# The first two modulation parts by column quarters, with six open groups of the first mixer multiplied in between

**Trace summary.** One profiled execution on the slowest core, in us unless ns is written; L12 is line 12 of the kernel. 1 busy time (PEld: TensorE's weight loads), 2 busy tenths in 40 slices (PEclk: granted clock), 3 DMA queues, 4 the chain that ended last, 5 costly groups with the idle time before them and its releaser, 6 DMA issues.

```text
span 2614.0 us, 54085 instructions
## 1 busy us (share of the span) xinstructions
PE 2567.3 (98%) x21414; PEld 2438.5 (93%) x21414; DVE 1691.6 (65%) x2347; ACT 1222.0 (47%) x1667; POOL 49.9 (2%) x98
## 2 busy tenths in 40 slices
PE   5999999999999999999999999999999999999999
PEld 1488889999999999999999999999999999999999
DVE  1388867686666666557655655554766776666667
ACT  1343455554444444446545444444544444444445
POOL 0000000000000000000000000000000000000000
PEclk9899999999999999999999999999999999999999
DMA  9988868466666666554544455555455555555554
GB/s 390 383 322 306 289 210 311 168 204 226 224 226 225 226 224 209 183 192 161 170 145 139 151 176 179 188 178 187 151 187 186 188 187 185 187 186 188 186 186 138
DMA packets 136065, 545.53 MB, mean 209 GB/s; under 512 B 15121, under 2 KB 15377, under 8 KB 123537
## 3 DMA queue, kind: packets, MB, share of 16 engines
q1 hardware_dynamic: 126288, 474.08, 54.1%
q0 software_dynamic: 9216, 67.11, 7.2%
q10 hardware_dynamic: 448, 2.75, 0.3%
HBM read 541.78 MB, written 2.10 MB: 208 GB/s over the span
## 4 chain that ended last, share of the span: by engine, by line
PE 94%; DMA 2%; DVE 2%; ACT 1%; issue 0%; ACTq 0%; DVEq 0%; SPq 0%
PE bank L1797 20%; PE bank L1799 20%; PE bank L1798 20%; PE bank L1943 9%; PE bank L1945 9%; PE bank L1944 9%; PE bank L1833 2%; DMA ada_pre<-in_ada_w 2%; PE bank L1883 1%; PE bank L1854 1%; DVE w_lo L1086 1%; ACT w_hi L540 1%; DMA bf<-in_f_bias 1%; PE bank L1901 1%; PE bank L1893 0%
## 5 line engine op out<-in xcount | busy, mean ns | idle before, releaser
L1086 DVE TENSOR_TENSOR w_lo<-raw,w_hi 128x1024 fp32r<-128x1024 f32 x836 | 1014.5, 1224 | 655.3 <-ACT w_hi L540 654.3
L540 ACT ACTIVATE w_hi<-raw 128x1024 fp32r<-128x1024 f32 x836 | 875.1, 1058 | 869.8 <-PE bank L1799 502.2
L1797 PE MATMUL bank<-h_hi,w_hi 128*128 128x258 f32 (+2 forms) x2832 | 803.4, 284 | 2.4 <-DVE tg L1400 0.8
L1798 PE MATMUL bank<-h_lo,w_hi 128*128 128x258 f32 (+2 forms) x2832 | 797.7, 282 | 0.0
L1799 PE MATMUL bank<-h_hi,w_lo 128*128 128x258 f32 (+2 forms) x2832 | 797.6, 282 | 0.0
L1797 PEld LDWEIGHTS bank<-h_hi,w_hi 128*128 128x128 f32 x2832 | 533.0, 188 | 19.0 <-issue 16.5
L1798 PEld LDWEIGHTS bank<-h_lo,w_hi 128*128 128x128 f32 x2832 | 533.1, 188 | 0.8 <-issue 0.7
L1799 PEld LDWEIGHTS bank<-h_hi,w_lo 128*128 128x128 f32 x2832 | 533.0, 188 | 0.0
L1943 PE MATMUL bank<-hid_hi,w_hi 128*128 128x256 f32 x1280 | 353.9, 276 | 0.0
L1944 PE MATMUL bank<-hid_lo,w_hi 128*128 128x256 f32 x1280 | 353.6, 276 | 0.0
L1945 PE MATMUL bank<-hid_hi,w_lo 128*128 128x256 f32 x1280 | 353.6, 276 | 0.0
(11 more groups left out here) (263 smaller groups left out, 3094.8 us busy)
## 6 DMA issues: line engine op xcount, KB each, us to landing
raw<-in_w_in SPq DMA_DIRECT2D x208, 512.0 KB, 4.3
raw<-in_w_ffn_up SPq DMA_DIRECT2D x176, 512.0 KB, 4.3
ada_raw<-in_ada_w POOLq DMA_DIRECT2D x64, 1024.0 KB, 7.1
raw<-in_w_gate SPq DMA_DIRECT2D x88, 512.0 KB, 4.2
raw<-in_w_up SPq DMA_DIRECT2D x88, 512.0 KB, 3.5
raw<-in_w_down SPq DMA_DIRECT2D x88, 512.0 KB, 4.1
raw<-in_w_ffn_down SPq DMA_DIRECT2D x88, 512.0 KB, 4.4
ada_pre<-in_ada_w SPq DMA_DIRECT2D x32, 1024.0 KB, 8.5
```

The lines of the kernel that those rows point to most:

```text
L540: act.activation(w_hi[:, slot], raw[:, slot], ACT.Copy).then_inc(hi_ready, 1)
L1086: dve.tensor_tensor(w_lo[:, slot], raw[:, slot], fp(w_hi[:, slot]), ALU.subtract).then_inc(lo_ready, 1)
L1797: pe.matmul(dst, wh, x_hi(kt), start=first and k == 0, stop=False)
L1798: pe.matmul(dst, wh, x_lo(kt), start=False, stop=False)
```

**Old kernel.**

| | us |
|---|---|
| median of 3 runs | 2616.19 (2614.68 to 2616.32) |
| profiled execution, span | 2614.0 |
| TensorE busy in it | 2567.3 (98%) |
| VectorE busy | 1691.6 (65%) |
| ScalarE busy | 1222.0 (47%) |

**Reference program.**

```python
c_act = jax.nn.silu(c)
mod = c_act @ ada_w[l] + ada_b[l]                    # [1, 6 * 2048]
sh1, sc1, g1, sh2, sc2, g2 = jnp.split(mod, N_MOD, axis=-1)
h = rms_norm(x, mix_pre_g[l]) * (1.0 + sc1[:, None, :]) + sh1[:, None, :]
y = hybrid_mixer(h, ...)
...
def hybrid_mixer(h, w_in, conv_w, conv_b, conv_ln_g, conv_ln_b, w_out):
    proj = h @ w_in
    q, k, v, a, g = jnp.split(proj, [...], axis=-1)  # 1024 columns each
    attn = moba_attention(heads(q), heads(k), heads(v))
    u = a * jax.nn.sigmoid(g)
    u = causal_depthwise_conv(u, conv_w, conv_b)     # 31 taps
    u = jax.nn.silu(layer_norm(u, conv_ln_g, conv_ln_b))
    return jnp.concatenate([attn, u], axis=-1) @ w_out
```

**Modification.** The host lays out the first two parts as `ada_first`: 32 pieces of 1 MB, in four column quarters, in each quarter four pieces of part 1 and then four of part 0; a piece holds 512 rows of a quarter's 512 columns. A quarter's eight pieces give four k-tiles of `h`. SyncE loads, among the pieces of quarters 1 to 3, the halves of six groups (three of `g`, three of `a`) that belong to the quarter of `h` before; TensorE multiplies them into six open banks. Behind the last piece come the fourth quarter of the six groups and the last two groups whole. The tiles of `ada_pre` and the copied rows move to other memory. Modulation rows and convolution steps that stood among the 32 halves of `a` and `g` are spread anew: 7 rows among the last eight of them and 25 in the first 36 halves of the heads (it was 16 and 16), with up to five convolution steps at a half instead of four. The keep_busy matmuls of the front are gone.

```diff
-ADA_HEADS = ((2, 4, 6, 8, 10), (0, 2, 4, 6, 8, 10), (0, 2, 4, 6, 8), (5, 7, 9, 11))
+ADA_HEADS = (range(9), (0, 1, 2, 4, 6, 8, 10, 11), (0, 1, 2, 4, 6, 8, 9, 10), (5, 7, 9, 11))
+OPEN = 6
+LOAD_AFTER, USE_AFTER = (0, 1, 2, 4, 5, 7), (0, 1, 3, 4, 7)
...
 # SyncE
-            for part in (1, 0):
-                with loop(sp, 4, (pre, 4)) as i:
...
-            with loop(sp, 4, (halves, 8)) as i:
-                a = sp.snap(i + N_A)
-                g = sp.snap(i + N_G)
-                k_tiles(w_in, g)
-                k_tiles(w_in, a)
+            def pre(i):
+                sp.wait_ge(pre_used, i + 1)
+                sp.dma_start(ada_pre[:, i % 4], ada_first[i]).then_inc(pre_loaded[i % 4], 16)
+            def opened(q, g):
+                half(block(w_in, q, (N_A if g % 2 else N_G) + g // 2))
+            for i in range(8):
+                pre(i)
+            for q in range(1, 4):
+                for n in range(8):
+                    pre(8 * q + n)
+                    if n in LOAD_AFTER:
+                        opened(q - 1, LOAD_AFTER.index(n))
+            for g in range(OPEN):
+                opened(3, g)
+            k_tiles(w_in, N_G + 3)
+            k_tiles(w_in, N_A + 3)
...
 # ScalarE
+            def copy_first(q, second):
+                act.wait_ge(pre_used, 4 + 8 * q + 4 + 4 * second)
+                act.activation(rows_pre[:, second], bank[:, B_V if second else B_P, :], ACT.Copy).then_inc(row_copied, 1)
+            def h_quarter(q):
+                act.wait_ge(pre_mod, 2 * q + 2)
+                for kt in range(4 * q, 4 * q + 4):
+                    h_tile(kt, SB, mod[:, 0])
...
+            copy_first(0, 1)
+            h_quarter(0)
+            for q in range(1, 4):
+                for _ in range(3):
+                    convert()
+                copy_first(q, 0)
+                for _ in range(2):
+                    convert()
+                copy_first(q, 1)
+                h_quarter(q)
+                convert()
...
 # VectorE
+            def scale_quarter(q):
+                finish_first(q, 1, B_P)
+                dve.wait_ge(pre_mod, 2 * q + 1)
+                dve.scalar_tensor_tensor(out=coef[:, 0, 4 * q:4 * q + 4], in0=mod[:, 1, 4 * q:4 * q + 4], scalar=1.0,
+                                         in1=g_mix1[:, 4 * q:4 * q + 4], op0=ALU.add, op1=ALU.mult).then_inc(coef_first, 1)
+                if q == 0:
+                    inverse(SEQ)
+                dve.wait_ge(coef_first, q + 1)
+                for kt in range(4 * q, 4 * q + 4):
+                    shift_term(kt)
+            def h_quarter(q):
+                finish_first(q, 0, B_V)
+                for kt in range(4 * q, 4 * q + 4):
+                    h_rest(kt, SB, mod[:, 0])
+            scale_quarter(0)
+            h_quarter(0)
+            for q in range(1, 4):
+                for _ in range(3):
                     convert()
+                scale_quarter(q)
+                for _ in range(2):
+                    convert()
+                h_quarter(q)
+                convert()
...
+            for n in range(8):
+                convert()
+                conv_ops(5)
...
-                    if taken < AT * (CONV_K + 1):
-                        tile, first = taken // (CONV_K + 1), taken % (CONV_K + 1)
-                        conv(tile, first, first + 4)
-                        taken += 4
+                    conv_ops(5 if body < 3 else 4)
...
 # TensorE
-            for n, b in enumerate((B_S, B_P)):
-                for kt in range(KT):
...
-                    elif kt >= KT - 5:
-                        keep_busy(1)
-                turn_rows(n, b)
-            keep_busy(4)
+            def piece(i):
+                q, second, pc = i // 8, i // 4 % 2, i % 4
+                pe.wait_ge(pre_loaded[i % 4], 16 * (i // 4 + 1))
+                if q and pc == 0:
+                    pe.wait_ge(pre_mod, 2 * q - 1 + second)
+                for r in range(4):
+                    kt = 4 * pc + r
+                    mm = pe.matmul(bank[32 * r:32 * r + 32, B_V if second else B_P, :],
+                                   cact[:, kt:kt + 1].to_broadcast([128, 32]), ada_pre[:, i % 4, 512 * r:512 * r + 512],
+                                   start=pc == 0, stop=pc == 3)
+                mm.then_inc(pre_used, 1)
+            def opened(b, q):
+                slot = halves.mod(RING)
+                pe.wait_ge(lo_ready, halves.at(1, RING + 1))
+                pe.wait_ge(h_ready, 4 * q + 4)
+                # 24 matmuls of one half into bank b, both output tiles in one bank
...
+            for n in range(8):
+                piece(n)
+                if n in (1, 2, 3, 4):
+                    if n == 4:
+                        pe.wait_ge(spread_ready, 5)
+                        turn_first(0, 0)
+                    for kt in range(4 * n - 4, 4 * n):
                         channel_sum(kt, SEQ)
+            turn_first(0, 1)
+            for q in range(1, 4):
+                for n in range(8):
+                    piece(8 * q + n)
+                    if n in USE_AFTER:
+                        opened(USE_AFTER.index(n), q - 1)
+                    if n == 3:
+                        turn_first(q, 0)
+                    if n == 7:
+                        turn_first(q, 1)
+                        if q == 1:
+                            pe.wait_ge(root_ready, 1)
+                        opened(5, q - 1)
+            for g in range(OPEN):
+                opened(g, 3)
             ada = 0
-            for body in range(4):
-                for n in range(8):
-                    quarter(n % 4, h1_hi, h1_lo, slice(0, SEQ), ready=(h_ready, 0) if body == 0 else None)
-                    if n % 2:
-                        ada_row(ada, B_N)
-                        ada += 1
+            for n in range(8):
...
+                if n:
+                    ada_row(ada, B_N)
+                    ada += 1
...
+                opened(n // 4, n % 4)
```

More of the change, by code:

```diff
@@ L132, in ds, with build @@
     return bass.ds(start, size)
-def build(nc, tokens, params, conv_taps, f_bias, ada_w, w_in, w_out, w_gate, w_up, w_down, w_in_2, w_f_2,
+def build(nc, tokens, params, conv_taps, f_bias, ada_first, ada_w, w_in, w_out, w_gate, w_up, w_down, w_in_2, w_f_2,
           w_attn_o_2, pool_w_2, w_pool_o_2, w_out_2, w_ffn_up_2, w_ffn_down_2, out):
@@ L177, in build @@
         h_whole_hi, h_whole_lo = rows("h_whole_hi", "hhi", 128, KT), rows("h_whole_lo", "hlo", 128, KT)
-        ada_pre = place("ada_pre", "hhi", 0, [128, 4, D])
+        ada_pre = place("ada_pre", "r3", 0, [128, 4, D])
+        rows_pre = place("rows_pre", "r2", 0, [128, 2, 512])
         y = place("y", "r1", 0, [128, KT, ALL])
@@ L276, in build @@
         pre_used = sem("pre_used")
+        pre_mod = sem("pre_mod")
+        ag_sig, ag_up = sem("ag_sig"), sem("ag_up")
         ada_loaded = [sem(f"ada_loaded{n}") for n in range(ADA_RING)]
@@ L282, in build @@
         mod_ready = sem("mod_ready")
-        coef_ready = sem("coef_ready")
+        coef_ready, coef_first = sem("coef_ready"), sem("coef_first")
         sq_ready = sem("sq_ready")
@@ L379, in _ @@
             sp.dma_start(pcol[:, 0, :], params[:, 0, :]).then_inc(c_loaded, 16)
-            pre = Count()
-            for part in (1, 0):
-                with loop(sp, 4, (pre, 4)) as i:
[L383 to L389, removed]
-            with loop(sp, 4, (halves, 8)) as i:
-                a = sp.snap(i + N_A)
-                g = sp.snap(i + N_G)
-                k_tiles(w_in, g)
-                k_tiles(w_in, a)
+            def pre(i):
[14 more added lines that the diff above has]
+            k_tiles(w_in, N_A + 3)
             with loop(sp, 4, (halves, 12)) as i:
@@ L485, in ada_load @@
                     gp.wait_ge(ada_used, before[-1] + 1)
-                gp.dma_start(ada_raw[:, slot], ada_w[128 * kt:128 * kt + 128, part * D:(part + 1) * D])\
+                gp.dma_start(ada_raw[:, slot], ada_w[128 * kt:128 * kt + 128, (part - 2) * D:(part - 1) * D])\
                   .then_inc(ada_loaded[slot], 16)
@@ L492, in _ @@
                 gp.memset(spread[32 * g:32 * g + 1, :], 1.0).then_inc(spread_ready, 1)
-            gp.wait_ge(ada_sum, 2)
+            gp.wait_ge(ada_sum, 8)
             for a in range(ADA_RING):
@@ L499, in _ @@
             gp.wait_ge(spread_ready, 5)
-            gp.wait_ge(mod_ready, 5)
+            gp.wait_ge(mod_ready, 3)
             gp.memset(acc[:, :], 0.0).then_inc(acc_zero, 1)
@@ L643, in _, with copy_rows @@
             cens = Count()
-            squares(xt, SB)
+            def copy_rows(n, b):
+                act.activation(rows_sb[:, n % 2], bank[:, b, :], ACT.Copy).then_inc(row_copied, 1)
+            def copy_first(q, second):
[5 more added lines that the diff above has]
+                    h_tile(kt, SB, mod[:, 0])
@@ L646, in _ @@
+            for kt in range(12):
+                square(xt, SB, kt)
+            copy_first(0, 0)
+            for kt in range(12, KT):
```

(177 more changed lines are left out.)

**Outcome.** Change in run time: +0.22%.

The changed kernel takes 2621.64 us (2620.72 to 2623.15, 10 runs), the kernel before 2615.92 us (10 runs beside it): a ratio of 1.0022 with a 95% interval of 1.0013 to 1.0031, so 0.2% slower. 2594 us had been forecast, 0.8% faster.

A forecast was written before the change was run, and what follows sets the result against it. Transfers were taken to pace the loading and TensorE, never pausing, everything behind it. 51 us of products hidden minus a 21 us later start gains 30 us, 8 given back: 2616 - 30 + 8 = 2594 us, range 2581 to 2611.

The forecast's parts named there:

- the first products set the end: Whole kernel: TensorE never pauses from 100.9 us, so the end moves with that start and whatever interrupts TensorE behind it.
- 51 us of them go behind the loading: Loading of the pieces: 18 weight halves at 2.83 us are multiplied there, so 51 us of products disappear behind the start.
- the next products would start 21 us later, at about 122 us: End of loading: 9.4 MB more add 23 us of transfers; last pieces at 118 us; net gain 51 - 21 = 30 us.
- nearly balanced: Each quarter of the loading: TensorE about 25 us against 28 us of transfers, the wait for h adding some.
- TensorE would be too busy in these quarters for the clock to fall: Loading: the reason given for not expecting waits for h to bring all 18 halves to 1.2 GHz.
- strongest way to slower: Loading: waits for h lower the clock, all 18 halves at 1.2 GHz, 51 us more, 2645 us; slower overall 0.09.
- about 8 us would be given back behind the start: Behind the start: 5 us for VectorE falling behind, 3 us for late pieces or halves or a lower clock.
- The 2594 us: Whole kernel: the forecast time, 2616 - 30 + 8, range 2581 to 2611; faster 0.85.

**Why the prediction was wrong.**

The main cause: in the changed kernel VectorE's and ScalarE's order puts the conversions of the next halves behind the chain that makes a quarter of `h`, so TensorE stops twice in every quarter of the loading, and its clock falls to 1.2 GHz behind each stop. With the conversions moved ahead and the row copy in front of the one half that arrives late, and nothing else changed, the kernel took 2594.09 us instead of 2621.64: these orders cost 27.5 us, all of the difference between a gain of 22 us and a loss of 6.

**That the first products set the end, and that 51 us of them go behind the loading: right, but for 2 us.** Six groups' products over three quarters of `h`, 18 halves at 2.83 us, were to vanish behind the transfers. Once TensorE hardly stopped, they did, and the time fell by 22 us against the kernel before. The 2.83 us hold a part of the row beside them: in the kernel before, a modulation row and two halves take 6.65 us, and in the heads of the changed kernel a row and one half take 3.93 us, so a half is 2.72 us and a row, shown as 0.99 us in the chain, costs 1.21. The 18 halves are 49 us.

**That the next products would start 21 us later, at about 122 us: wrong, and this is the step that failed.** The forecast compared 25 us of TensorE's work in a quarter with 28 us of transfers, called it "nearly balanced", and let the wait for `h` add "some". The last row of the parts was turned at 143.9 us and products resumed at 148.9, 27 us later than forecast, with one of the 18 halves still to do. The comparison itself was nearly right: with the orders mended a quarter took 27.7 and 28.9 us at 400 to 419 GB/s, TensorE worked for about 27 of the 27.7 us (it waited 0.7), with two turned rows of 0.8 us that the 25 had left out, and its products went on at 122.41 us. What was missing is a third path, and it is a sequence rather than a sum: turned row, a share of `h` on VectorE (1.67 us) or on ScalarE and VectorE, then the conversion of the next half (1.2 us, behind the first turn; with ScalarE's rounding before it, behind the second), then TensorE. TensorE waited 2.3 us behind the first turn and 4.2 us behind the second, six times in all, 19.5 us. The diff shows it: `scale_quarter` and `h_quarter` stand between the conversions of halves that TensorE needs right behind the turn.

ScalarE had rounded the half of the first stop by 53.40 us. VectorE was idle up to 55.63 us, waiting for the turned row, and did not touch the half until 57.62. The Trainium skill, page "TensorE: Matmul & The Clock Gate", lists in the table at its head the queues of ScalarE and VectorE as strictly first in, first out; the trace agrees with that: VectorE stood idle beside ready work for 2.2 us (53.40 to 55.63).

**That TensorE would be too busy in these quarters for the clock to fall: wrong.** The granted clock was 0.78 to 0.91 of full between 60 and 140 us, and the halves behind the stops ran partly or wholly with products 0.21 us apart instead of 0.12: 4.4 us (58.89 to 63.33) and 5.3 us (74.01 to 79.33) instead of 2.7, 1.7 and 2.6 us each, 13 us for six. Unread matmuls in the stops, with the chains that cause them left in place, held the clock at 1.00 between 60 and 140 us and took 13.2 us off the changed kernel (2608.41 us). So the forecast's strongest way to slower, all 18 halves at 1.2 GHz, was partly what happened: for the six halves behind the stops. The Trainium skill, page "TensorE: Matmul & The Clock Gate", Part 1, "What's actually happening", names the two levels 1.2 and 2.4 GHz, the lower after idling; the spacings of 0.21 and 0.12 us agree.

**That about 8 us would be given back behind the start: too large.** 5 us of it were for VectorE, which in the heads takes five convolution steps at a half instead of four. TensorE's products of the heads span 188.2 us in the changed kernel (202.1 to 390.3) and 178.2 in the kernel before (207.3 to 385.5), with 28 modulation rows among them against 20. Eight rows at 1.21 us are 9.7 us of these 10.0, and they are gone from the projections before. So the trace leaves about 0.3 us for VectorE, although it is busy for 16 to 20 us in 20 between 180 and 360 us. Steps at the old number were not tried. A low clock did cost time, but in the loading.

The account of the measured 5.7 us: 17 halves are out of the way when products resume (46.2 us gained), but they resume 48.0 us later (148.87 against 100.90), and the half that follows runs at 1.2 GHz (some 2.6 us). That is 4.4 us, and at the end of the heads the changed kernel is 4.8 us behind (390.3 against 385.5). The last us, behind the heads, stays open. With all 18 halves moved behind the loading the kernel took 2622.19 us, the same to 0.6 us; there 2.6 us are the first products at 1.2 GHz, and of the 5.9 us between the profiled executions 2.8 are lost only behind 1050 us, far from what was changed, and why stays open.

**The 2594 us** came out to the tenth in the kernel with the orders mended. That is luck in part: there the products went on at 122.41 us, as forecast, but with 17 halves of 2.72 us done this gains about 25 us and not 30, and about 2 us are lost behind it and not 8.

**What to carry to other kernels.**

When work is moved into a stretch that another resource bounds, adding up each engine's work there is not enough: follow, for every point at which the engine stops for a new input, which instruction feeds its next piece of work, and what stands ahead of that instruction in its own engine's order. Put conversions whose inputs are ready ahead of a chain that waits on the engine they feed, and put an instruction that waits for a late transfer behind the chain's own instruction on that engine, not before it. A stop of TensorE is to be priced with the slower products that follow it; here 19.5 us of stops brought 13 us more. And take the price of a step from the distance between steps with it and without it: a row of 0.99 us cost 1.21.

**What the runs showed of the hardware.**

Behind a stop of 2.30 us, with a turned row and one piece just before it, the next products started 0.21 us apart instead of 0.12, and behind a stop of 4.2 us a whole half of 24 matmuls ran so. Transfers of 1 MB pieces and 512 KB halves mixed on one queue ran at 400 to 419 GB/s between 60 and 120 us in the kernel with the orders mended, about the 409 GB/s of the pieces alone at 60 to 80 us in the kernel before. A modulation row between two halves, 0.99 us in the chain, lengthened the stream of products by 1.21 us.
